# The 1025th query is scored with the first 384, the third group's two score tiles share one PSUM bank, and the work around them is placed anew

## The diff under test

The neighbour's query moves from the end of the third group to column 384 of the first; scores are taken over 385, 384 and 256 columns, and `placed` puts the query's column there in dqm, qn and qp (of the third piece, 1 column goes to column 384 and 256 to 769 on). The halo matmuls, POOL's copies and the halo arithmetic move to g == 0 with it. In the third group both score tiles go to one bank (2 x 256 columns), the four banks in turn. ACT copies one of the two banks at a "d" group's end, DVE the other. `PLACES` is new. The dq projection uses `QA` in place of `QG`. c_q tiles and their sums have fixed banks; the third group's tiles are copied raw by ACT to SBUF, its sum, root and cqn follow behind the first scores, and the weights' DMAs and memsets are issued in another order. In the first block x_sum stands behind 4 chunks, ckv_sum behind 11, and the fourth value tile takes bank 7. `cst` comes in two transfers, the second (1408 of 1780 bytes a row) much later. The gates start from bank 3.

```diff
+CQ_BANKS = [(4, 5, 6, 7), (0, 2, 3, 4), (5, 7, 1, 5)]
+N4_BANKS = [1, 6, 7]
-HALO = 256
+SCORED = [(0, 385), (385, 384), (769, 256)]
+HALO = 384
+def placed(i):
+    return [(256, 1, HALO), (0, 256, 769)] if i == 2 else [(0, 384, SCORED[i][0])]
+def first_bank(g):
+    return ((0, 424), (0, 390), (1, 260))[g]
+def second_bank(g):
+    return (1, 390) if g < 2 else (0, 260)
 PLACES = [
-    [("qp", 0, (0, 0)), ("qn", 0, (0, 1)), ("kn", 0, (2, 3, 4, 5)), ("turn", 0, (6,)), ("kn", 1, (6, 7, 8, 9)),
-     ("kn", 2, (10, 11, 12, 13)), ("kn", 3, (16, 16, 16, 16)), ("qp", 1, (17, 18)), ("vm", 0, (19, 20, 21, 22)),
-     ("turn", 1, (23,)), ("qn", 1, (24, 25)), ("vm", 1, (26, 27, 28, 30)), ("vm", 2, (32, 32, 32, 32)), ("qp", 2, (32, 33)),
-     ("qn", 2, (34, 35)), ("vm", 3, (36, 38, 40, 42)), ("turn", 2, (39,))],
-    [("qn", 0, (0, 0)), ("kn", 0, (0, 1, 2, 3)), ("kn", 1, (4, 5, 6, 7)), ("kn", 2, (8, 9, 10, 10)), ("vm", 0, (11, 12, 13, 13)),
-     ("kn", 3, (16, 16, 16, 16)), ("qn", 1, (17, 18)), ("vm", 1, (19, 20, 21, 22)), ("vm", 2, (23, 24, 26, 27)),
-     ("vm", 3, (32, 32, 32, 32)), ("qn", 2, (32, 34))],
+    [("qp", 0, (0, 0)), ("qn", 0, (1, 2)), ("turn", 0, (5,)), ("kn", 0, (4, 6, 7, 8)), ("vm", 0, (9, 10, 11, 12)),
+     ("qn", 1, (13, 14)), ("kn", 1, (16, 16, 16, 17)), ("qp", 1, (18, 19)), ("kn", 2, (20, 21, 22, 23)), ("turn", 1, (24,)),
+     ("vm", 1, (25, 26, 27, 28)), ("kn", 3, (30, 31, 32, 32)), ("qp", 2, (32, 33)), ("vm", 2, (34, 35, 36, 37)),
+     ("turn", 2, (38,)), ("qn", 2, (39, 40)), ("vm", 3, (41, 42, 43, 44))],
+    [("qn", 0, (0, 0)), ("kn", 0, (2, 4, 6, 8)), ("vm", 0, (10, 11, 12, 13)), ("kn", 1, (16, 16, 16, 17)), ("qn", 1, (18, 19)),
+     ("kn", 2, (20, 21, 22, 23)), ("vm", 1, (24, 25, 26, 27)), ("kn", 3, (30, 31, 32, 32)), ("vm", 2, (32, 33, 34, 35)),
+     ("qn", 2, (36, 37)), ("vm", 3, (38, 39, 40, 41))],
 ]
...
             ckv_tiles(0)
-            x_sum(0)
...
-                if kc == 7:
+                if kc == 3:
+                    x_sum(0)
+                if kc == 10:
                     ckv_sum(0)
-            dv_tile(0, 3)
+            bank_of["dv", 0, 3] = claim(7)
+            for kc in range(KC):
+                dv_part(0, 3, 7, kc)
...
-                for g, (c0, n) in enumerate(QG):
+                for g, (c0, n) in enumerate(QA):
                     roped(R_DQ + h * 3 + g, ("dq", h // 2), h % 2 * 128, 128, c0, n, lambda kc, c0, n: hA[:, kc, c0:c0 + n])
...
-                    b = bank_of["cq", g, cc] = turn_of(every)
+                    b = claim(CQ_BANKS[g][cc])
...
-                    emptied[b] = (DVE, ("cqn", g, cc))
-                    if g and cc == 0 or g == 2 and cc == 3:
...
+                    emptied[b] = (DVE, ("cqn", g, cc)) if g < 2 else (ACT, ("cq_raw", cc))
+                    if g and cc == 0:
+                        n4_sum(g - 1)
...
             def s_unit(u):
...
-                    b = claim(u % 2 * 2 + a)
+                    b, at_col = (u % 2 * 2 + a, 0) if g < 2 else (u % 4, a * n)
+                    if g < 2 or a == 0:
+                        claim(b)
...
             s_unit(0)
+            n4_sum(2)
             s_unit(1)
...
+            turn[0] = 3
             for jb in range(8):
...
+                    if g == 2:
+                        if cc:
+                            aw.wait_ge(MM.sem, MM.at("n4", "sum", 1))
+                        act.activation(out=cq_raw[cc], in_=ps[:, CQ_BANKS[g][cc], 0:n],
+                                       func=AF.Copy).then_inc(ACT.sem, ACT.up("cq_raw", cc))
...
             for u in range(len(UNITS)):
                 if u + 1 < len(UNITS):
                     exp_unit(u + 1)
+                if u == 0:
+                    n4_root(2)
+                if u and UNITS[u - 1][0] == "d" and UNITS[u - 1][3] == 15:
+                    _, h, g, _ = UNITS[u - 1]
+                    a, n = second_bank(g)
+                    aw.wait_ge(MM.sem, MM.at("pv", u - 1))
...
+                    act.activation(out=dall[:, a, 0:n], in_=ps[:, 4 + a, 0:n],
+                                   func=AF.Copy).then_inc(ACT.sem, ACT.up("o_read", "d", h, g, a))
...
-                for a in (0, 1) if g < 2 else (1, 0):
...
+                a, n = first_bank(g)
+                v.tensor_copy(out=dall[:, a, 0:n], in_=ps[:, 4 + a, 0:n]).then_inc(DVE.sem, DVE.up("o_read", "d", h, g, a))
...
+                if u == 1:
+                    cq_norm(2)
...
                 if name == ("uq", 0):
-                    ow.wait_ge(MM.sem, MM.at("cq", 2, 3))
...
+                    ow.wait_ge(MM.sem, MM.at("cq", 0, 2))
+                if name == ("ukv", 0):
+                    ow.wait_ge(MM.sem, MM.at("cq", 2, 1))
...
-            sp.dma_start(out=cst[:], in_=cst_d[:, :]).then_inc(CST.sem, CST.up("cst"))
+            sp.dma_start(out=cst[:, 0:CS_CW], in_=cst_d[:, 0:CS_CW]).then_inc(CST.sem, CST.up("cst"))
...
             sp.dma_start(out=lamv[:], in_=lamv_d[:, :]).then_inc(LAMV.sem, LAMV.up("lamv"))
+            sp.dma_start(out=cst[:, CS_CW:NCST], in_=cst_d[:, CS_CW:NCST]).then_inc(CONV.sem, CONV.up("conv"))
```

More of the change, by code:

```diff
@@ L521, in _, with n4_sum @@
             for h in range(8):
-                for g, (c0, n) in enumerate(QG):
+                for g, (c0, n) in enumerate(QA):
                     roped(R_DQ + h * 3 + g, ("dq", h // 2), h % 2 * 128, 128, c0, n, lambda kc, c0, n: hA[:, kc, c0:c0 + n])
+            def n4_sum(g):
+                n = QA[g][1]
+                b = claim(N4_BANKS[g])
+                for kc in range(4):
+                    pw.wait_ge(ACT.sem, ACT.at("n4", "sq", g, kc))
+                    m = pe.matmul(ps[:, b, 0:n], lhsT=ones[:, :], rhs=n4_sq[:, g % 2, kc, 0:n], start=kc == 0, stop=kc == 3)
+                m.then_inc(MM.sem, MM.up("n4", "sum", g))
+                emptied[b] = (DVE, ("n4", "w", g))
             for g, (c0, n) in enumerate(QA):
@@ L532, in _ @@
                     m.then_inc(MM.sem, MM.up("cq", g, cc))
-                    emptied[b] = (DVE, ("cqn", g, cc))
-                    if g and cc == 0 or g == 2 and cc == 3:
-                        gi = g if cc else g - 1
-                        ni = QA[gi][1]
-                        b = bank_of["n4", gi] = turn_of(every)
-                        for kc in range(4):
-                            pw.wait_ge(ACT.sem, ACT.at("n4", "sq", gi, kc))
-                            m = pe.matmul(ps[:, b, 0:ni], lhsT=ones[:, :], rhs=n4_sq[:, gi % 2, kc, 0:ni], start=kc == 0,
-                                          stop=kc == 3)
-                        m.then_inc(MM.sem, MM.up("n4", "sum", gi))
-                        emptied[b] = (DVE, ("n4", "w", gi))
+                    emptied[b] = (DVE, ("cqn", g, cc)) if g < 2 else (ACT, ("cq_raw", cc))
+                    if g and cc == 0:
+                        n4_sum(g - 1)
             released = [6, 7]
@@ L1267, in rope @@
                 after("rope_sin", r)
-                if type(out) is tuple:
-                    tt(out[0], u_[0:64], t_[0:64], ALU.add, "rope_low", r)
-                    tt(out[1], u_[64:128], t_[64:128], ALU.add, "rope", r)
+                if type(out) is list:
+                    for i, (rows, cols, part) in enumerate(out):
+                        tt(part, u_[rows, cols], t_[rows, cols], ALU.add,
+                           *(("rope", r) if i == len(out) - 1 else ("rope_part", r, i)))
                 else:
@@ L1431, in fill @@
                     vw.wait_ge(MM.sem, MM.at("rope_turned", r))
+                    if r == R_QP:
+                        after("cqn", 2, 3)
                     tt(qpt[:, 1, 0:n], ps[:, b, 0:n], sin_lo[:, c0:c0 + n], ALU.mult, "rope_sin", r)
                     after("rope_sin", r)
-                    tt(qp[0][0:64, c0:c0 + n], qpt[0:64, 0, 0:n], qpt[0:64, 1, 0:n], ALU.add, "rope_low", r)
-                    tt(qp[1][64:128, c0:c0 + n], qpt[64:128, 0, 0:n], qpt[64:128, 1, 0:n], ALU.add, "rope", r)
+                    for s0, k, d0 in placed(i):
+                        for a in range(2):
+                            rows = slice(a * 64, a * 64 + 64)
+                            tt(qp[a][rows, d0:d0 + k], qpt[rows, 0, s0:s0 + k], qpt[rows, 1, s0:s0 + k], ALU.add,
+                               *(("rope", r) if a and s0 == 0 else ("rope_part", r, a, s0)))
                 elif what == "kn":
@@ L1507, in o_latent @@
                 v.reciprocal(out=minv[:, 0:nc_], in_=ps[:, b, 128:130 * nc_:130]).then_inc(DVE.sem, DVE.up("m_inv", h, g))
[L1508 to L1509 removed]
+                if g == 0:
+                    v.reduce_sum(out=hden[:, 2:3], in_=ps[:, b, 391:407], axis=AX.X).then_inc(DVE.sem, DVE.up("halo_mden", h))
                 after("m_inv", h, g)
@@ L1771, in _ @@
                     halo_copies("d", name[1] - 1)
+                if name == ("ukv", 1):
+                    ow.wait_ge(POOL.sem, POOL.at(*copied[0]))
+                    ow.wait_ge(DVE.sem, DVE.at("cqn", 2, 3))
```

(2 more changed lines are left out.)

183 lines of the change are left out of this document (103 added, 80 removed).

## What the kernel has to compute

```
h = rms_norm(x); c_q, c_kv, k_pe, dq, dk, dv, gates = split(h @ w_in)
q  = rms_norm(c_q) @ w_uq   (8 heads x (128 + 64 rotary));  kv = rms_norm(c_kv) @ w_ukv   (8 x (128 + 128))
y_a = softmax((q_nope k_nope + rope(q_pe) rope(k_pe)) * 192**-0.5) v @ w_o_mla
o   = (softmax(dq0 dk0 / 8) - lam * softmax(dq1 dk1 / 8)) dv;  y_b = rms_norm(o) * 0.2 @ w_o_diff    (8 heads)
x += (sigmoid(g_a) * y_a + sigmoid(g_b) * y_b) @ w_out
x += cross attention of rms_norm(x) to 256 memory tokens
x += (silu(conv3(h w_up)[:F]) * conv3(h w_up)[F:]) @ w_down;   out = rms_norm(x)
```

## The kernel as it stood

| what | us |
|---|---|
| median of 3 runs | 2417.09 (2416.16 to 2602.21) |
| the profiled execution | 2416.83 |
| its span, slowest core (1) | 2414.7 |
| spans of the 8 cores | 2409.5 to 2414.7 |
| PE busy | 2361.5 (98%) |
| DVE, ACT, POOL busy | 1207.9, 1008.6, 161.9 |

### Its profile

How to read it: one execution, slowest core, us unless ns; L and a number is a source line. 1 busy time by engine, 2 the same in 40 slices (tenths; PEclk the granted TensorE clock), 3 DMA queues, 4 the chain that set the end, 5 groups by cost and what they waited for, 6 DMA issues and landing times.

```text
span 2414.7 us, 44815 instructions; the slowest of 8 cores (2409.5 to 2414.7 us)
## 1 busy us (share of the span) xinstructions
PE 2361.5 (98%) x17401; PEld 1515.6 (63%) x17401; DVE 1207.9 (50%) x2103; ACT 1008.6 (42%) x1488; POOL 161.9 (7%) x396
## 2 busy tenths in 40 slices
PE   6999998999999999999999999999999999999998
PEld 2444465777777776666666666664666466546656
DVE  5745574545454443453333345763566356526645
ACT  3535674888888884121112356220122022102236
POOL 1000020000010000000000000000000000000000
PEclk9999999999999999999999999999999999999999
DMA  9514223000001003465648532444344444454443
GB/s 242 139 36 60 46 36 46 11 8 11 9 10 30 7 6 54 91 111 97 126 94 175 88 53 36 73 86 75 66 77 83 75 71 79 85 88 79 74 78 140
DMA packets 39372, 172.11 MB, mean 71 GB/s; under 512 B 3840, under 2 KB 8832, under 8 KB 30976
## 3 DMA queue, kind: packets, MB, share of 16 engines
q0 software_dynamic: 30240, 138.49, 33.5%
q1 hardware_dynamic: 8928, 30.78, 3.9%
HBM read 293.05 MB, written 8.39 MB: 125 GB/s over the span
## 4 chain that ended last, share of the span: by engine, by line
PE 95%; ACT 1%; DMA 1%; DVE 1%; issue 1%; POOL 0%; DVEq 0%; ACTq 0%; POOLq 0%
PE ps L874 25%; PE ps L886 13%; PE ps L738 9%; PE ps L509 7%; PE ps L656 7%; PE ps L757 5%; PE ps L745 5%; PE ps L470 5%; PE ps L629 4%; PE ps L637 2%; PE ps L639 2%; PE ps L440 2%; PE ps L594 1%; PE ps L769 1%; PE ps L802 1%; PE ps L530 1%
## 5 line engine op out<-in xcount | busy, mean ns | idle before, releaser
L874 PE MATMUL ps<-h,wslg 128*128 128x342 bf16 (+1 forms) x4224 | 615.8, 308 | 0.0
L874 PEld LDWEIGHTS ps<-h,wslg 128*128 128x128 bf16 x4224 | 409.8, 97 | 205.4
L1061 ACT ACTIVATE pT<-ps 128x768 bf16<-128x768 f32 (+1 forms) x576 | 418.2, 741 | 82.0 <-PE ps L639 31.9
L1188 ACT ACTIVATE cbuf<-ubuf,cst 128x1025 f32<-128x1025 f32 x88 | 109.3, 1242 | 548.1 <-DVE ubuf L1231 548.1
L886 PE MATMUL ps<-aT,wslg 128*128 128x512 bf16 (+2 forms) x1320 | 271.1, 365 | 0.0
L738 PE MATMUL ps<-hA,wslg 128*128 128x342 bf16 (+1 forms) x1440 | 224.2, 308 | 0.0
L886 PEld LDWEIGHTS ps<-aT,wslg 128*128 128x128 bf16 x1320 | 127.6, 97 | 139.3
L629 PE MATMUL ps<-dqm,dk 128*128 128x384 bf16 (+1 forms) x768 | 175.1, 310 | 12.6 <-ACT pT L1061 5.7
L738 PEld LDWEIGHTS ps<-hA,wslg 128*128 128x128 bf16 x1440 | 139.6, 97 | 69.4
L656 PE MATMUL ps<-dv,pT 128*128 128x129 bf16 x2048 | 182.8, 220 | 0.0
L1697 DVE SCALAR_TENSOR_TENSOR cbuf<-ubuf,cst,cbuf 128x1025 f32<-128x1025 f32 x88 | 113.2, 1287 | 128.7 <-ACT cbuf L1188 128.7
(11 more groups left out here) (263 smaller groups left out, 2858.0 us busy)
## 6 DMA issues: line engine op xcount, KB each, us to landing
wslg<-wflat POOLq DMA_DIRECT2D x103, 512.0 KB, 6.0
wslg<-wflat POOLq DMA_DIRECT2D x23, 1024.0 KB, 13.1
wslg<-wflat POOLq DMA_DIRECT2D x28, 704.0 KB, 7.2
wsl<-wflat POOLq DMA_DIRECT2D x11, 1024.0 KB, 10.3
xst<-xkv SPq DMA_DIRECT2D x10, 1024.0 KB, 6.9
xst<-xkv POOLq DMA_DIRECT2D x6, 1024.0 KB, 27.4
xa<-xq SPq DMA_DIRECT2D x2, 2050.0 KB, 18.3
xb<-xq SPq DMA_DIRECT2D x2, 2050.0 KB, 16.2
```

The costliest lines, as they stand in the source:

```text
L874: m = pe.matmul(ps[:, b, 0:n], lhsT=wv[:, kc, :], rhs=h3[:, kc, c0:c0 + n], start=kc == 0, stop=kc == KC - 1)
L1061: act.activation(out=pT[:, u % 4, :, 0:n], in_=ps[:, u % 2 * 2:u % 2 * 2 + 2, 0:n], func=AF.Exp, scale=float(64.0 ** -0.5 if kind == "d" e ...
```

## Timing with the edit

Faster: a run takes 0.74% less time than it did.

The changed kernel takes 2399.07 us, the median of four runs, against 2416.66 us for the kernel before; the ratio is 0.9926, with a 95% interval from 0.9908 to 0.9944. That is 0.7% less, inside the 2% that count as no change, and 3 us over the forecast. The profiled execution took 2398.76 us.

What follows compares the result with a forecast made beforehand. PE, busy 98% of the span, was taken as the bound, so only its idle or low-clock time could be won. Savings 3.3 + 8.5 + 8.6 + 0 + 0.4 = 20.8 us took 2416.8 to 2396.0 us; range 2386 to 2408.

Steps and rivals of the forecast that it cites:

- Gates: Gates after attention: starting at bank 3 costs 0, all banks empty; the later gates' weights stay hidden.
- Start, 3.3 forecast: Kernel start: two 1.8 us waits go, 0.4 from cst's shorter first transfer; slowest core gains 3.3 us, bounds 1 and 4.5.
- c_q, 8.5 forecast: c_q and first attention units: waits on cqn go, scores come earlier; 8.5 us on the slowest core, bounds 5.6 and 9.5.
- Third group in odd heads: Odd heads: four banks bring back some 2.0 us; with new places 2.15 us a head, 8.6 for four.
- ScalarE's copies: Group borders of attention: ACT copying one bank beside DVE brings no gain, no loss; a 0.15 to 0.2 us wait stays.
- Even heads: Even heads with new places: two early fills eat the third group's gain; 0 us a head, bounds -1.5 and +2.5.
- Step (b): Even heads, step 39: qn 2 needs vm 2's bank, whose cast stands behind o_diff; PE stands 1.6 to 1.7 us.
- Step (a): Even heads, step 25: vm 1 takes kn 2's bank, emptied behind o_diff; PE loses 0.8 us, before 0.66.
- The root's two ScalarE operations: Odd heads, step 42: the root's two ACT operations, 0.15 us of the 1.5 us loss expected to remain.
- (1): Rival: even heads gain as well, four banks letting PE run deeper; 7 us more, 2389 us; chance 22%.
- (2): Rival: ScalarE becomes the bound, its 24 bank copies delaying exponentials; 10 us if all paid, 2406 us; chance 20%.
- (3): Rival: even heads' two stops each bring a low-clock stretch, 26 us paid, slower at 2422 us; chance 4%.

Runs made afterwards that it cites:

- experiment 4: Changed kernel with the third c_q sum, its root and cqn ahead of the first scores and exponential, as before the change: 2403.2 us.
- experiment 3: Changed kernel with each of the third group's two score tiles in a bank of its own again: 2406.7 us.
- experiment 6: Changed kernel with the odd heads' side work at the steps of before, one bank a unit kept: 2401.2 us, single run.
- experiment 5: Changed kernel with both bank copies of a "d" group on DVE, one after the other: 2401.6 us, single run.
- experiments 2, 7 and 8: Changed kernel with even heads' o_diff and end later, 2398.4 us; instead third query before third value tile, 2397.5; that plus odd heads' fourth value tile spread, 2398.6.
- experiment 9: Changed kernel with, in even heads, the third query ahead of the third value tile and the second group's root and end three steps later: 2391.6 us.
- experiment 1: Changed kernel with the order at the start as before (x_sum, ckv_sum and the fourth value tile's bank): 2399.7 us.

## Review

### Why the prediction held, and where it did not

The sum was right within 3.6 us of span (20.8 forecast, 17.2 measured), partly because errors cancelled, and 1.6 of the 17.2 are the clock of two executions (below, *Gates*). By its own steps:

*Start, 3.3 forecast, none measured* (0.7 us longer in the profiled pair, 0.9 us shorter in the median of all cores with either order). Both stops went and the second block began 3 us earlier, as forecast. The step that failed is "Next is the x transfers of the second block, about 1.5 us ahead of need". Next is DVE's accb for the second x_sum: the transfers come in by way of DVE, whose chain waits for them and then has 8.7 us of work left. Before, accb ended near 67.0 us and PE reached it at 67.7, 0.7 us later; more than about 1 us could not come out. That row was in the trace of before. Of the 0.4 us for the shorter first transfer of cst no experiment shows anything.

*dq, 0*: the stretch takes 180.3 us in both. No experiment undid the new dq groups or the neighbour's move by themselves.

*c_q, 8.5 forecast (9.2 on core 1), 8.9 measured to the first values and 9.4 to the sixth unit's scores*, with the order and the clock as forecast: no wait on cqn, no window under 1.00. Experiment 4 shows the part of the sum's order, 2.4 us and up to 0.9 for the clock; the rest is argued from the waits that are gone.

*Third group in odd heads, 8.6 forecast, 7.5 measured* (1.64, 1.98, 2.06, 1.82). Here the total hid a wrong step. "Some 2.0 come back" was put down to the four banks; they gave 0.8 (experiment 3), the new places 0.7 (experiment 6), ScalarE's copies 0.4 (experiment 5), together all of it. I had priced the empty step and not asked how many empty steps are left: before, steps 35 to 47 had no side work, after only 42 to 47.

*ScalarE's copies, no gain, no loss*: the wrong term next to the start. They bring 4.2 us (experiment 5), 0.4 an odd head and 0.6 in each of heads 2, 4 and 6.

*Even heads, 0 forecast; heads 2, 4 and 6 longer by 0.1, 0.4 and 0.1, head 0 shorter by 0.7 on the slowest cores, longer by 0.15 in the median of the cores* (on core 1 its first units before ran at the low clock, so that is c_q's gain). Step (b), a stop of 1.6 to 1.7 us at step 39 on the cast of vm 2, four times, is in the trace as four waits of 1.6 us, and its chain is the one I gave. By its own numbers it comes to 1.75 us (5.9 less 4.15). Step (a) was put at 0.8 us; step 25 loses 0.3. The gains that the stop eats are there: 0.6 us a head by the one bank (experiment 3) and 0.6 by the copies (experiment 5). What I did not see is that (b) covered two other readers of the same chain, which only experiments 2, 7 and 8 showed.

*The root's two ScalarE operations, 0.15 forecast*: step 44 of odd heads lost 0.47 to 0.59. The size came from the operations' own time, and their price was the wait ahead of them.

*End, 0.4 forecast*: PE's last wait is 1.1 us, where it was 1.2. *Gates, 0 forecast, 1.6 us gained*, and by no work of the change: before, core 1 had a clock of 0.83 from 2380 to 2396 us where core 4 had 1.00, and cores 0 to 3 took 1467.8 us for this stage, cores 4 to 7 1465.3. After, core 7 took 1466.2 and cores 0 to 3 1465.3. In the later executions all cores take 1465.3 to 1465.5.

*The rivals.* (1) Even heads did not gain; experiment 9 shows that the 7 us I gave for it were there, behind DVE's order. (2) ScalarE is not the bound: with its 24 copies taken away attention grew (experiment 5). (3) The clock did not fall at the even heads' stops, as the window over 572 to 574 us shows. The Trainium skill, "TensorE: Matmul & The Clock Gate" (A second HAM failure mode: psum-queue depth-cycling), has the clock swing where PE idles briefly between groups as it cycles through banks. This case agrees at the stop of 3.60 us and on five cores at that of 2.31 us (0.58 behind it on core 0), and not at stops of 1.60 us. In between, stops of one length did both: 2.32 us on core 2 of experiment 4, and the 2.36 us ahead of x_sum on core 7 of the changed kernel, were followed by 1.00. Among the 88 waits for accb (experiment 1) the low level came with 17, of 1.97 to 3.11 us, and not with 7 others, of 2.08 to 2.64 us. So the stop's length, by which the prediction decided, settles only the short ones.

### What to carry to other kernels

Before you price the removal of a wait, look up when the next thing that PE needs from that engine is ready: here DVE's second sum allowed 1 us of the 3.3. When a stop stays the same size and only moves as you take causes away, list every reader of the late chain (banks, operands, and what other in-order engines do for it), since a wait of another engine hides behind the one that PE shows. Confirm a total that comes out right by undoing its parts one at a time; mine was right with the terms for the start, the banks and the copies wrong.

### What was not expected of the hardware

The granted clock has values between its two levels over long busy stretches. In the profiled execution of the changed kernel, core 0:

```profile
52.00:56.00 4.00, 4.00 (x17) 1.70 (x16) 4.00 (x9) 1.75 (x2) 0.00 (x0) 0.84 0.93 317
56.00:60.00 4.00, 4.00 (x17) 1.63 (x15) 4.00 (x8) 2.84 (x4) 0.00 (x0) 0.81 0.79 285
```

PE had not stopped since 48 us at the latest; the 64 matmuls of the block took 16.7 us, where at a clock of 1.00 they take 14.0 (experiment 1). None of the twelve experiments' executions showed it at this place: their lowest mean from 50 to 68 us, 0.91 on cores 3 and 7 of experiment 1, came from the low level behind stops of 3.03 and 2.13 us. The changed kernel's order at the start stood in eleven of them, so the order alone does not call it forth; what does stays open. A theory built on one trace, as mine in experiment 1, can rest on just such a stretch. A similar one stood in the tail of the kernel before, here core 1, and is worth 2.5 us of a comparison:

```profile
2380.00:2396.00 16.00, 16.00 (x137) 13.61 (x136) 8.08 (x16) 10.70 (x25) 0.00 (x0) 0.83 0.46 173
```
